# The queries of the differential units projected with features on the partitions

**Trace summary.** The page is one execution under the profiler, slowest core; times in us unless marked ns, Lnnn a source line. Parts: engine busy times, 40 slices in busy tenths (PEclk is TensorE's granted clock), DMA queues, the critical chain, the costliest instruction groups (busy, mean ns, idle before and its releaser), DMA issues.

```text
span 640.6 us, 14865 instructions; the slowest of 8 cores (629.2 to 640.6 us)
## 1 busy us (share of the span) xinstructions
PE 575.5 (90%) x4718; PEld 558.7 (87%) x4718; DVE 440.8 (69%) x826; ACT 355.4 (55%) x822; POOL 240.9 (38%) x487
## 2 busy tenths in 40 slices
PE   2777899989889878789999999999999999999994
PEld 1776889979889768779999898999999999999994
DVE  4887675573662673888777575657699999995441
ACT  4573546444535663857766464547466666664440
POOL 3567586675672783472221002610122323320000
PEclk9998799999987996989999989999999999999997
DMA  8444012111120014332342363435366666667621
GB/s 232 156 142 140 27 32 69 27 47 31 26 75 2 27 57 166 100 100 79 96 147 97 99 179 124 140 100 178 115 197 205 201 199 198 196 182 237 183 89 54
DMA packets 25340, 76.04 MB, mean 119 GB/s; under 512 B 3632, under 2 KB 6704, under 8 KB 25136
## 3 DMA queue, kind: packets, MB, share of 16 engines
q1 hardware_dynamic: 25264, 75.09, 38.8%
HBM read 74.24 MB, written 0.84 MB: 117 GB/s over the span
## 4 chain that ended last, share of the span: by engine, by line
PE 67%; issue 8%; DVE 8%; POOL 8%; ACT 6%; DMA 2%; DVEq 0%; POOLq 0%; ACTq 0%; SPq 0%
PE bank L746 10%; PE bank L748 9%; PE bank L747 9%; PE ps_s L746 5%; PE ps_s L748 5%; PE ps_s L747 4%; PE bank L773 4%; PE bank L774 4%; PE bank L775 4%; PE turned L886 3%; PE ps_o L913 2%; DVE wkv_lo L1377 1%; POOL rstd L604 1%; DVE wq_lo L1377 1%; DMA w_raw<-in_w_in_units 1%
## 5 line engine op out<-in xcount | busy, mean ns | idle before, releaser
L1491 DVE TENSOR_TENSOR blk_lo<-blk_raw,blk_hi 128x1024 fp32r<-128x1024 f32 (+1 forms) x104 | 125.9, 1213 | 28.8 <-ACT blk_hi L1163 28.0
L1163 ACT CAST blk_hi<-blk_raw 128x1024 fp32r<-128x1024 f32 (+1 forms) x108 | 110.4, 1024 | 35.2 <-PE bank L748 32.4
L773 PE MATMUL bank<-wkv_hi,xk_hi 128*128 128x256 f32 x320 | 96.4, 301 | 18.2 <-DVE xk_lo L1386 11.9
L774 PE MATMUL bank<-wkv_lo,xk_hi 128*128 128x256 f32 x320 | 93.0, 291 | 0.0
L775 PE MATMUL bank<-wkv_hi,xk_lo 128*128 128x256 f32 x320 | 93.0, 291 | 0.0
L773 PEld LDWEIGHTS bank<-wkv_hi,xk_hi 128*128 128x128 f32 x320 | 63.9, 200 | 20.6 <-issue 19.5
L774 PEld LDWEIGHTS bank<-wkv_lo,xk_hi 128*128 128x128 f32 x320 | 64.1, 200 | 0.7
L735 POOL TENSOR_TENSOR gated<-conv 128x206 f32<-128x206 f32 x22 | 31.9, 1449 | 86.8 <-DVE conv L1675 74.8
L775 PEld LDWEIGHTS bank<-wkv_hi,xk_lo 128*128 128x128 f32 x320 | 63.8, 199 | 0.0
L746 PE MATMUL bank<-h_hi,blk_hi 128*128 128x208 f32 x224 | 62.2, 278 | 0.0
L748 PE MATMUL bank<-h_hi,blk_lo 128*128 128x208 f32 x224 | 61.4, 274 | 0.0
(11 more groups left out here) (269 smaller groups left out, 2014.2 us busy)
## 6 DMA issues: line engine op xcount, KB each, us to landing
blk_raw<-in_blocks SPq DMA_DIRECT2D x100, 512.0 KB, 4.5
w_raw<-in_w_in_units SPq DMA_DIRECT2D x22, 384.0 KB, 3.4
x_raw<-in_x_turned SPq DMA_DIRECT2D x8, 512.0 KB, 7.1
blk_raw<-in_blocks SPq DMA_DIRECT2D x8, 384.0 KB, 3.5
x_raw<-in_mem_turned SPq DMA_DIRECT2D x2, 512.0 KB, 5.2
mem_raw<-in_mem_turned SPq DMA_DIRECT2D x1, 1024.0 KB, 7.1
xq_raw<-in_window_turned SPq DMA_DIRECT2D x1, 832.0 KB, 11.2
x<-in_window_turned SPq DMA_DIRECT2D x1, 832.0 KB, 5.0
```

The source lines that it names most:

```text
L773: nc.tensor.matmul(out, x[0][:, k, :], w_hi[:, k, :], start=k == 0, stop=False)
L774: nc.tensor.matmul(out, x[0][:, k, :], w_lo[:, k, :], start=False, stop=False)
L1163: nc.scalar.copy(blk_hi[:, b % RING, 0:k, :], blk_raw[:, b % RAWS, 0:k, :]).then_inc(blk_hi_done, 1)
L1491: nc.vector.tensor_tensor(blk_lo[:, b % RING, 0:k, :], blk_raw[:, b % RAWS, 0:k, :], f32(blk_hi[:, b % RING, 0:k, :]), ALU.subtract).then_ ...
```

**Old kernel.**

- time, median of 3 runs: 640.45 us (637.72 to 695.36)
- profiled execution: 642.15 us
- span of its slowest core: 640.6 us
- span of the cores: 629.2 to 640.6 us, granted clock 0.964 to 0.983
- TensorE busy: 575.5 us, 90% of the span
- VectorE, ScalarE, GpSimd busy: 440.8, 355.4, 240.9 us

**Task.**

```python
def _partial_rope(x, cos, sin):
    return jnp.concatenate([_rotate(x[..., :PARTIAL_ROPE_DIM], cos, sin), x[..., PARTIAL_ROPE_DIM:]], axis=-1)
...
    h = _rmsnorm(x, norm_mix_g)
    proj = jnp.einsum('bsd,de->bse', h, w_in)
    dq, dk, dv, gq, gk, gv = jnp.split(proj, SPLITS, axis=-1)

    dq = _partial_rope(dq.reshape(B, S, DIFF_HEADS, 2, DIFF_QK_DIM).transpose(0, 2, 3, 1, 4), cos_p, sin_p)
    dk = _partial_rope(dk.reshape(B, S, DIFF_HEADS, 2, DIFF_QK_DIM).transpose(0, 2, 3, 1, 4), cos_p, sin_p)
...
        s = jnp.einsum('bhmqd,bhmkd->bhmqk', qb.astype(jnp.float32), kf) * scale
        p = jax.nn.softmax(s, axis=-1)
        a = p[:, :, 0] - lam * p[:, :, 1]
```

**Change tried.** In units 0 to 3 the query tiles leave the list of projections. Instead the weights (turned so that features come out on the partitions) are stationary and all 208 query tokens move, in two halves of 12 matmuls in the slots where the two query tiles stood. The result has features on the partitions already, so there is no transpose. VectorE applies the rope straight from PSUM, with cosine and sine tables of 128x208 that are loaded and then multiplied by rstd of each token once, in unit 0: for this the sum of squares of the query tokens is also spread to all partitions by a matmul, VectorE brings it to the mean, and GpSimd takes it to the power -1/2 over 128x208. ScalarE and VectorE then split the queries. On the host the query and key columns of a head are reordered, so that the turning features sit in aligned groups of 8 partitions. Left out below: the tiles' addresses, the new semaphores' names, and two renamings of the tuple of slots.

```diff
 
-    if u == 0:
-        return (0, 1, *Q_TILES, *range(2, NK))
-    return (*Q_TILES, *range(NK)) if u <= GQA_UNIT else Q_TILES
+    if u in DIFF_UNITS:
+        return tuple(range(NK))
+    return (*Q_TILES, *range(NK)) if u == GQA_UNIT else Q_TILES
+
+
+def unit_places(u):
+
+    return (0, 1, *Q_TILES, *range(2, NK)) if u == 0 else (*Q_TILES, *range(NK))
 
...
         if u == 0:
-            place = unit_tiles(0).index(t)
-            steps.append(("proj_begin", t))
+            place = unit_places(0).index(t)
+            if t < NK:
+                steps.append(("proj_begin", t))
             steps.append(("x_sum", t))
...
             steps.extend(ahead[place])
+        if u in DIFF_UNITS and t in Q_TILES:
+            steps.append(("queries", u, t - NK))
+            if u:
+                steps.append(("qk", *unturned.pop(0)))
+                if t == Q_TILES[1]:
+                    steps.append(("query_rope", u))
+            elif t == Q_TILES[1]:
+                steps.append(("query_tables",))
+            return
         steps.append(("proj", u, t))
...
                 steps += diff_late(u - 2, slot)
+            if u in DIFF_UNITS and slot == (2 if u else 9):
+                steps += [("query_split", u)] if u else [("query_rope", 0), ("query_split", 0)]
             if u >= 1:
...
             return max(last) + 1
+
+        def queries_bank(u):
+
+            return ps_m[:, 0:WIN] if u else ps_s[:, 0:WIN]
+
+        def query_weights_used(engine, u):
+
+            if u - 1 in DIFF_UNITS:
+                engine.wait_ge(queries_done, u)
+            elif u:
+                engine.wait_ge(proj_done, PROJ["proj", u - 1, Q_TILES[1]] + 1)
 
...
                         sp.dma_start(axial_sin[:, :, :], a["axial_sin"]).then_inc(axial_in, 16)
+                elif kind == "query_tables":
+                    sp.wait_ge(x_split, split_no(Q_TILES[0]) + 1)
+                    sp.wait_ge(squared, X_SUMS["x_sum", Q_TILES[1]] + 1)
+                    sp.dma_start(q_cos[:, :], a["query_cos"]).then_inc(tables_in, 16)
+                    sp.dma_start(q_sin[:, :], a["query_sin"]).then_inc(tables_in, 16)
                 elif kind == "w_hi" and what[0]:
...
                 pool.wait_ge(loaded, 16 * loads)
-                if u:
-                    pool.wait_ge(proj_done, PROJ["proj", u - 1, Q_TILES[1]] + 1)
+                query_weights_used(pool, u)
                 for j, k in enumerate((2 * i, 2 * i + 1)):
...
                     pool.wait_ge(roped, n)
+                if u in DIFF_UNITS:
+                    halved = lambda z: z.rearrange("p (h s e) -> p h s e", s=2, e=HD // 2)[:, :, :, 0:half]
+                    x, ra, rb = halved(natural(u, t)[0:r, 0:P]), halved(work[0:r, 0, 0:P]), halved(work[0:r, 1, 0:P])
+                    both = cos[0:r, t, :].rearrange("p (s e) -> p s e", s=2).unsqueeze(1).to_broadcast([r, heads, 2, half])
+                    nc.gpsimd.tensor_tensor(ra, x, both, ALU.mult).then_inc(pool_step, 1)
+                    for side in range(2):
+                        factor = sin[0:r, t, side * half:(side + 1) * half].unsqueeze(1).to_broadcast([r, heads, half])
+                        nc.gpsimd.tensor_tensor(rb[:, :, side, :], x[:, :, 1 - side, :], factor, ALU.mult).then_inc(pool_step, 1)
+                    steps += 3
+                    pool.wait_ge(pool_step, steps)
+                    nc.gpsimd.tensor_tensor(x, ra, rb, ALU.add).then_inc(roped, 1)
+                    return
                 nc.gpsimd.tensor_tensor(ra, x, cos[0:r, t, :].unsqueeze(1).to_broadcast([r, heads, width]), ALU.mult).then_inc(pool_step, 1)
...
                     rows_rstd(*what)
+                elif kind == "query_tables":
+                    pool.wait_ge(x_split, split_no(Q_TILES[0]) + 1)
+                    pool.wait_ge(squared, X_SUMS["x_sum", Q_TILES[1]] + 1)
+                    nc.gpsimd.memset(q_turned[:, :], 0.0).then_inc(table_step, 1)
+                    pool.wait_ge(mean_done, X_SUMS["x_sum", Q_TILES[1]] + 1)
+                    nc.gpsimd.tensor_tensor(diag[:, :], diag[:, :], neg_half[:, 0:1].to_broadcast([P, WIN]), ALU.pow).then_inc(table_step, 1)
+                    pool.wait_ge(tables_in, 32)
+                    pool.wait_ge(table_step, 2)
+                    nc.gpsimd.tensor_tensor(q_cos[:, :], q_cos[:, :], diag[:, :], ALU.mult).then_inc(table_step, 1)
+                    nc.gpsimd.tensor_tensor(q_sin[:, :], q_sin[:, :], diag[:, :], ALU.mult).then_inc(table_step, 1)
                 elif kind == "mem_diag":
...
 
+            def queries(u, part):
+
+                if part == 0 and u == 1:
+                    pe.wait_ge(mean_done, X_SUMS["x_sum", NK - 1] + 1)
+                elif part == 0 and u == 2:
+                    pe.wait_ge(mem_row_done, 1)
+                elif part == 0 and u > 2:
+                    pe.wait_ge(finished, u - 2)
+                if u == 0:
+                    pe.wait_ge(x_split, split_no(Q_TILES[0]) + 1)
+                for k in range(part * KT // 2, (part + 1) * KT // 2):
+                    if u and k % 2 == 0:
+                        pe.wait_ge(w_split, u * W_PIECES + k // 2 + 1)
+                    ins = three(queries_bank(u), [((wq_hi[:, k, :], wq_lo[:, k, :]), (xq_hi[:, k, :], xq_lo[:, k, :]))], first=k == 0, last=k == KT - 1)
+                if part:
+                    ins.then_inc(queries_done, 1)
+
             def score(n):
...
                     pe.wait_ge(exp_done, n)
+                if is_diff(w):
+                    pe.wait_ge(query_lo, w + 1)
                 pe.wait_ge(turn_lo, queries_turned(w))
...
                     proj(*what, range(KT // 2 if what[0] == 0 else 0, KT))
+                elif kind == "queries":
+                    queries(*what)
                 elif kind == "qk":
...
                         pe.wait_ge(mean_done, n - 1)
-                    nc.tensor.matmul((ps_m, ps_o)[n % 2][0:r, 0:1], part_sum[:, n % SUMS, 0:r], ones[:, 0:1], start=True, stop=True).then_inc(summed, 1)
+                    if t == NK + 2:
+                        pe.wait_ge(query_roped, 2)
+                    bank = (ps_m, ps_o)[n % 2]
+                    if t in Q_TILES:
+                        nc.tensor.matmul(bank[:, P:P + r], ones[:, :], part_sum[:, n % SUMS, 0:r], start=True, stop=True)
+                    nc.tensor.matmul(bank[0:r, 0:1], part_sum[:, n % SUMS, 0:r], ones[:, 0:1], start=True, stop=True).then_inc(summed, 1)
                 elif kind == "mem_row":
...
                     pe.wait_ge(out_squared, w + 1)
+                    pe.wait_ge(query_roped, min(w + 3, DIFF_HEADS))
                     if w:
...
                 act.wait_ge(loaded, 16 * loads)
-                if u:
-                    act.wait_ge(proj_done, PROJ["proj", u - 1, Q_TILES[1]] + 1)
+                query_weights_used(act, u)
                 for j, k in enumerate((2 * i, 2 * i + 1)):
...
                         rows = slice(m * HD, (m + 1) * HD)
-                        if u in DIFF_UNITS:
-                            nc.scalar.mul(diff_q[rows, u % 2, m, q0:q0 + r], bank[rows, 0:r], QK_SCALE)
-                            ins = nc.scalar.mul(diff_qz[rows, u % 2, m, q0:q0 + r], bank[rows, 0:r], QK_SCALE)
-                        elif u == GQA_UNIT:
+                        if u == GQA_UNIT:
                             ins = nc.scalar.copy(gqa_q[rows, m, q0:q0 + r], bank[rows, 0:r])
...
                     ins.then_inc(head_summed, 1)
+                elif kind == "query_split":
+                    u, = what
+                    act.wait_ge(query_roped, u + 1)
+                    for m in range(2):
+                        rows = slice(m * HD, (m + 1) * HD)
+                        for z in (diff_q, diff_qz):
+                            ins = nc.scalar.mul(z[rows, u % 2, m, :], q_rot[rows, :], QK_SCALE)
+                    ins.then_inc(query_hi, 1)
                 elif kind == "qk":
...
                 dve.wait_ge(summed, n + 1)
+                if t in Q_TILES:
+                    q0 = QT[t - NK][0]
+                    nc.vector.tensor_scalar(diag[:, q0:q0 + r], (ps_m, ps_o)[n % 2][:, P:P + r], 1.0 / D, EPS, ALU.mult, ALU.add)
                 nc.vector.tensor_scalar(mean_sq[0:r, t:t + 1], (ps_m, ps_o)[n % 2][0:r, 0:1], 1.0 / D, EPS, ALU.mult, ALU.add).then_inc(mean_done, 1)
...
                         q0 = QT[t - NK][0]
-                        if u in DIFF_UNITS:
-                            ins = nc.vector.scalar_tensor_tensor(diff_q[other, u % 2, m, q0:q0 + r], bank[rows, 0:r], QK_SCALE,
-                                                                 f32(diff_q[rows, u % 2, m, q0:q0 + r]), ALU.mult, ALU.subtract)
-                        elif u == GQA_UNIT:
+                        if u == GQA_UNIT:
                             ins = nc.vector.tensor_tensor(gqa_q[other, m, q0:q0 + r], bank[rows, 0:r], f32(gqa_q[rows, m, q0:q0 + r]), ALU.subtract)
...
                 ins.then_inc(turn_lo, 1)
+
+            def query_rope(u):
+
```

(47 more changed lines are left out.)

**After the run.** The edit cost 6.1% of the run time.

The kernel with the change takes 677.89 us (median of 4 runs, 677.09 to 679.26). Against the kernel before, on the same chip, the ratio is 1.061 with a 95% interval of [1.0583, 1.0636]: about 39 us slower. Two of the four executions of the kernel before beside it were slow ones (693.48 and 695.36 us), so the ratio and the 39 us are taken against the two others, 637.72 and 640.45 us. The profiled execution took 677.63 us, its slowest core 676.1 us.

What follows compares the result with a forecast made beforehand. TensorE was taken to bound 66 to 240 us, and unit 0 a chain through each tile's rstd from GpSimd. Sum: 640.5 + 29.7 - 3 + 1 - 5.5 = 662.7 us; predicted 663, between 655 and 670 us.

Steps and rivals of the forecast that it cites:

- one wide power on GpSimd: Unit 0, behind the second query tile's rstd: 208 columns at 0.157 us each take 33 us, making tile 2's rstd 29.7 us late.
- 3 us that should have come back in unit 0: Unit 0: about 3 us of the delay come back, because one tile's split and squares are done in advance.
- 5.5 us that should have been saved in units 1 to 3: Units 1 to 3, on TensorE's path: fewer query matmuls, transposes, evictions and ropes save 5 to 6 us; 5.5 in the sum.
- VectorE's 1.5 us more a unit: VectorE gets about 1.5 us more work a unit, which was said to fall in slack.
- forecast 1.7 us a unit: TensorE's query matmuls take 2.7 us a unit instead of 4.4, saving 1.7 us a unit, on the path in units 1 to 3.
- 1 us for a lower clock and the rope of unit 0: 1 us is lost to a lower clock after the pause and to the query rope at the end of unit 0.

**Why the direction was right and the size too small.**

The change was forecast to cost 22.5 us, for a time of 655 to 670 us. It cost 39 us, and the 677.89 us lie 8 us above that range. The main cause of the loss, one wide power on GpSimd, was forecast; two other terms of the sum failed, 3 us that should have come back in unit 0 and 5.5 us that should have been saved in units 1 to 3.

**The main cause, as forecast: one power on GpSimd.** The prediction took the power over 128x208, which brings 1/rms of each token into the query tables, from three narrow powers of the kernel before, and came to 33 us. It took 33.51 us. All of it lies in a chain that TensorE can't run ahead of, since the rstd (1/rms) of the next key tile stands behind it in GpSimd's order: the eviction of that tile by ScalarE waits for it, and TensorE waited 31.2 us for the eviction. Put alone into the kernel before, the power made unit 0 30.3 us longer, left units 1 to 4 as they were, and made the kernel 5.4% slower. With a multiplication of the same shape (0.53 us) in its place the changed kernel took 646.64 us, 1.4% over the kernel before instead of 6.1%. Both show the same: 30 to 32 of the 39 us.

**The first miss: 3 us that would come back.** The prediction counted on one tile's squares and split being done during the pause, so that unit 0 would catch up. The evictions of tiles 2 to 7 in unit 0 start at 41.2, 45.5, 51.6, 56.5, 61.5 and 66.4 us before, and at 71.4, 75.7, 81.8, 86.8, 91.7 and 96.6 us after, on the same core. The offset stays at 30.2 to 30.3 us, so nothing came back: every tile behind the pause is paced as before, by the chain through its own rstd. Without the power unit 0 was 2.1 us shorter than before the change; the evictions, ropes and turns of the query tiles are gone from it, which is the likely reason and was not tried alone.

**The second miss, the larger: TensorE's saving of 5.5 us in units 1 to 3.** The prediction said that TensorE bounds these units and that VectorE's 1.5 us more a unit fall into slack. The matmul saving was real: TensorE's busy time fell by 5.6 us in all. But units 1 to 3 took 8.5 us more instead of 5.5 less (+6.9, +1.0, +0.6), and that is 14 us of error. A small part of the 5.5 us was misread besides: the query matmuls at half clock from 189 to 195 us, which were counted as unit 3's, belong to unit 4 (unit 3's last key tile was evicted at 185.8 us), and the change leaves the queries of unit 4 as they were. Without them the sum is three times 1.7, 5.1 us.

**Units 2 and 3.** TensorE's saving reached only the step to key tile 0, and there it was worth 1.0 to 1.2 us. Behind it the path of the unit is the chain from the scores to the maximum on VectorE and the exp on ScalarE, with the next eviction behind the exp. Here the change put the query rope on VectorE ahead of the low part of the softmax weights, for which the mix waited 0.74 us, and the query split ahead of the maximum, which then began 2.8 us after the scores instead of 1.6. The step to tile 1 grew by 1.9 us, from 4.6 to 6.5. With the split moved to a slot without scores and the rope behind the turn (the power left out in this run and the next), that step was 4.5 us again, and these two units took 39.4 and 40.7 us, 0.9 and 1.6 less than before the change. So the place of the work is the cause, and half to nearly all of the forecast 1.7 us a unit was there to be had. With both moved to a slot ahead of another maximum they took 43.8 and 44.9 us. VectorE was busy for 63% of the stretch from 66 to 188 us before (76.9 of 122 us). Much of the rest is waiting that the chain itself makes, and work put ahead of the maximum did not fit into it.

**Unit 1.** It took 6.9 us more (7.5 without the power). The prediction had here no more than its share of 1 us for a lower clock and the rope of unit 0. The ropes and splits of units 0 and 1 follow each other there, among them two reductions of squares of 1.9 us each on VectorE, and a row sum of the memory tokens shares the bank of unit 1's queries and waits for the second rope: TensorE stood 6.0 us for it. ScalarE's timeline after the change shows the same chain, first the split of unit 0 behind its rope, then the key turn, which must wait for the split:

```profile
97.78 0.26 ACT L1235 CAST key_hi<-turned 64x128 fp32r<-64x128 f32 x1
101.25 0.38 ACT L1291 ACTIVATE diff_q<-q_rot 64x208 fp32r<-64x208 f32 x1 [3.21 <-DVE q_rot L1566]
101.53 0.36 ACT L1291 ACTIVATE diff_qz<-q_rot 64x208 fp32r<-64x208 f32 x1
101.91 0.38 ACT L1291 ACTIVATE diff_q<-q_rot 64x208 fp32r<-64x208 f32 x1
102.19 0.36 ACT L1291 ACTIVATE diff_qz<-q_rot 64x208 fp32r<-64x208 f32 x1
102.57 0.26 ACT L1234 CAST key_hi<-turned 64x128 fp32r<-64x128 f32 x1
```

The long wait had a second effect. In it the granted clock fell to half, from 106.9 to 113.8 us, and the eviction of tile 1 came behind its projection instead of behind the exp:

```profile
110.01 0.56 PE L951 MATMUL ps_m<-ones,part_sum 128*128 128x1 f32 x2 [6.05 <-DVE q_rot L1566]
...
116.19 0.47 ACT L1267 ACTIVATE nat<-bank,rstd 128x256 f32<-128x256 f32 x1 [1.07 <-PE bank L832]
```

This wait of ScalarE is there on all 8 cores, 0.8 to 2.1 us (median 1.3), and without the power too (0.9 to 2.3, median 2.0). It is not there before the change, and at most 0.1 us with the power alone. With the power left out and the rope cut from six instructions to one, TensorE stood only 1.0 to 2.4 us for the rope, ScalarE did not wait on 7 of the 8 cores, and unit 1 took 39.8 us instead of 44.6. So 4.8 of the 7.5 us come from the length of the two ropes, by an estimate from these rows about 2 of them through the half clock; no run changed the clock alone.

The half clock directly behind the pause has no part in it, since without the pause the loss is the same, and with the pause alone unit 1 keeps its 37.1 us. Nor has the wait of unit 1's queries for their bank: taking away these 5.1 us left unit 1 at 44.3 us. The other 2.7 us were not taken apart; the split of unit 0 is the likeliest, which the rows above show ahead of the key turn, but no run moved it. Nor did a run give the row sum of the memory tokens a bank of its own, so how much of unit 1's loss the shared bank makes stays open.

**What the change would be worth without the power** is then still a loss, 1.4% over the kernel before, and 0.6% with the splits moved. Both kernels leave the 1/rms out of the query tables, so another way to bring it there isn't in these numbers.

The Trainium skill, in GPSIMD Engine Reference, section "Elementwise — side-by-side cycle accounting", gives about 2.6 cycles an element at 1.2 GHz for a tensor_tensor addition: an estimate of 0.45 us for 208 columns, before the cost of the start. The multiplication of this shape took 0.53 to 0.63 us here, so the trace agrees for it. For the power the measurement decides: 33.5 us with the same instruction and the same shape, as the three narrow powers of this kernel's own trace had told.

**What to carry to other kernels.**

Before an operation is made wider, read its price for each column from the same operation at two or three widths in the trace. Here a power over 208 columns cost sixty times a multiplication of the same instruction name, and at one column its 0.55 us did not look dear. Where several engines walk one list in order, slack is not a store that added work can draw on: ask ahead of which instruction of the chain (here the maximum behind the scores) the new work stands, and put it into a slot that has none. A long new wait on TensorE is not yet a cost; one of 5.1 us was, when taken away, worth nothing. And compare stages core by core at the same clock: a gain of 1.0 us in a unit was hidden here by a stretch at half clock on six of eight cores.

**What the runs showed of the hardware.**

A power on GpSimd cost 0.16 us for each column, down to the last of 208 (33.51 us in the changed kernel, 33.53 us over a tile of ones), while a multiplication cost 0.53 us for all 208. With ones as the data it was no faster, so the length did not depend on the values in these two cases. On VectorE the rope's multiplications over 8 partitions took as long as one over 128:

```profile
L1562 DVE TENSOR_TENSOR q_turned<-ps_m,q_sin 8x208 f32<-8x208 f32 x12 | 4.4, 371 | 0.2
...
L1563 DVE TENSOR_TENSOR q_rot<-ps_m,q_cos 128x208 f32<-128x208 f32 x3 | 1.1, 375 | 0.0
```

These are 371 and 375 ns: the columns counted and not the partitions, so turning 32 of 128 features cost four instructions of full length. The Trainium skill says in VectorE: DVE Perf Modes, section "Why `tensor_reduce` can't reduce along partition axis", that the engine streams along the free dimension with an independent lane for each partition; the two rows agree.

In the idle stretch of 31 us the granted clock fell to half, from 45.5 to 76.2 us on the slowest core (with the power alone 31 to 41 us of the first 90 were at half clock, by core). It cost nothing that could be found: the spacing of the evictions behind it was that of before to 0.1 us, as unit 0 was paced by the chain through rstd and not by TensorE. Where TensorE had no such slack, half clock did cost: 3.4 us of it in units 2 and 3 made two steps 6.2 and 3.0 us long instead of 5.3 and 2.4, 1.5 us in all.
